# First head's value projections moved from the start of a scan into the end of attention

### What is the reference?

```python
hq, hi, hff, hfb, hgate, aq, ak, av = split_in(h @ w_in)
o_hg, s_f, s_b = hgrn2_mixer(hq, hi, hff, hfb, hgate, lb_fwd, lb_bwd, norm_g, s_fwd0, s_bwd0)
...
    q = heads(jax.nn.silu(hq.astype(f32)))
    v = heads(hi.astype(f32))          # the value projections of the scan
    f = lb + (1.0 - lb) * jax.nn.sigmoid(hf.astype(f32))   # per direction
...
o_att = block_attention(q, k_all, v_all)
y = jnp.concatenate([o_hg, o_att], axis=-1) @ w_out
```

### What does the change do?

The maxima of V, F1 and F0 are taken in attention's units 5 to 7. They go out to memory and come back spread over all partitions; in unit 9 VectorE makes their scales, and in units 10 and 11 ScalarE and VectorE split V and F0. TensorE projects V in units 15 (four tiles), 16 (four) and 17 (one), into score banks that the context units leave free; ScalarE copies them out in three instructions. The scan begins with F0, and splits there Q, F1 and G.

```diff
 class Attention:
+    AHEAD = (0, 1, 2)
+    SPLIT = (0, 2)
+    V_BANKS = (512, 1024, 2048)
+    V_PER = 4
...
+    def spread_ahead(self, sp):
+        count = len(self.AHEAD)
+        flat = self.K.spread[5:5 + count, :].rearrange("j p -> (j p)")
+        sp.wait_ge(self.next_max, count)
+        sp.dma_start(flat.rearrange("(p j) -> p j", j=count), self.K.scan_rmax[:, 0:count]).then_inc(self.max_stored, 16)
+        sp.wait_ge(self.max_stored, 16)
+        sp.dma_start(self.first_rows[:], flat.unsqueeze(0).broadcast_to([P, count * P])).then_inc(self.max_rows, 16)
...
+        def scan_values(u, *tiles):            # TensorE
+            if u < NU - 3:
+                return
+            for i in tiles:
+                if i == 0:
+                    pe.wait_ge(self.ahead_lo, 1)
+                at, n = self.V_BANKS[i // self.V_PER] + (i % self.V_PER) * P, 0
+                for k in range(KT):
+                    for a, w in PASSES:
+                        last = nc.tensor.matmul(self.S5[:, at:at + P], self.K.A[a][:, k, i * P:(i + 1) * P], self.K.scan_w[0][w][:, k, :],
+                                                start=(n == 0), stop=(n == 3 * KT - 1))
+                        n += 1
+                if i % self.V_PER == self.V_PER - 1 or i == NT - 1:
+                    last.then_inc(self.ahead_v, 1)
...
             main(pe, u + 1, 1)
+            if u == NU - 2:
+                scan_values(u, 4)
             turn(u, 2)
             turn(u, 3)
+            if u == NU - 3:
+                scan_values(u, 0)
             main(pe, u + 1, 2)
+            if u == NU - 2:
+                scan_values(u, 5)
             turn(u, 4)
             turn(u, 5)
+            if u == NU - 3:
+                scan_values(u, 1)
             tails(pe, u + 1, 1)
+            if u == NU - 1:
+                scan_values(u, 8)
             values(u, 0)
...
             turn(u, 7)
+            if u == NU - 3:
+                scan_values(u, 2)
...
             main(pe, u + 1, 3)
+            if u == NU - 2:
+                scan_values(u, 6)
...
             self.turn_queries(pe, u + 2)
+            if u == NU - 3:
+                scan_values(u, 3)
...
             inverse_rows(u)
+            if u == NU - 2:
+                scan_values(u, 7)
...
+        def weights_hi(n):                     # ScalarE, in units 10 and 11 after probs_hi(u, 5)
+            b = self.SPLIT[n]
+            act.wait_ge(self.ahead_scaled, 1)
...
+            nc.scalar.activation(K.scan_w[b][0][:], K.scan_raw[:, b], ACT.Copy, scale=self.first_scale[:, b:b + 1]).then_inc(self.ahead_hi, 1)
+        def scan_values(j):                    # ScalarE: 0 in unit 16 after exponents(u + 1, 1); 1 and 2 at its end
+            a, b = self.V_PER * j, min(self.V_PER * (j + 1), NT)
+            act.wait_ge(self.ahead_v, j + 1)
+            act.wait_ge(self.pv, self.first[NU - 2] - 2)
+            nc.scalar.activation(K.scan_v[0][:, a:b, :].rearrange("p t k -> p (t k)"), self.S5[:, self.V_BANKS[j]:self.V_BANKS[j] + (b - a) * P],
+                                 ACT.Copy, scale=self.first_inverse[:, 0:1])
...
-            if u in (12, 13, 14):              # VectorE, at the end of a unit
-                next_weight_max(u - 12)
+            if u in (5, 6, 7):
+                next_weight_max(self.AHEAD[u - 5])
+            elif u == 9:
+                ahead_scales()
+            elif u in (10, 11):
+                weights_lo(u - 10)
             elif u in (16, 17):
                 next_weight_max(u - 13)
 def hgrn_phase(nc, K, place, banks):
...
-            project(0, V_, *range(NT))         # TensorE
             for b in (F0, Q_, F1):
                 project(0, b, 0, 1, 2)
...
-            split(0, V_)                       # ScalarE
-            split(0, F0)
             split(0, Q_)
+            evacuate(0, F0, 0)
             split(0, F1)
-            evacuate(0, V_, *range(NT))
+            evacuate(0, F0, 1)
             split(0, G_)
-            evacuate(0, F0, 0, 1, 2)
+            evacuate(0, F0, 2)
             log_gate(0, 0)
             split(1, V_)
             evacuate(0, Q_, 0, 1, 2)
...
-            split(0, V_)                       # VectorE
+            split(0, Q_)
             link(nc.vector.tensor_scalar(lb[:, 2], lb[:, 1], -1.0, None, ALU.mult))
             columns(0)
-            split(0, F0)
-            split(0, Q_)
             split(0, F1)
             row_max(1, 0, V_, F0, Q_, F1).then_inc(w_max, 1)
             split(0, G_)
```

More of the change, by code:

```diff
@@ L65 @@
 MIX_FEED_AT = MIX_W_AT + 43008
+SCAN_V_AT = 162336
 SCAN_COLS = (HGW, 3 * HGW, 2 * HGW, 0, 4 * HGW)
@@ L1055, in __init__ @@
         self.low, self.rsum, self.rinv = (late(n, [P, 2, HPK]) for n in ("score_min", "prob_sums", "prob_sum_inverse"))
+        self.first_rows = late("first_w_max_rows", [P, len(self.AHEAD) * P])
         assert late.at <= SCAN_RAW_AT
+        self.first_max, self.first_unit, self.first_scale, self.first_inverse = (
+            K.cols[:, C_BMOD + 6 * KT + 8 + i * len(self.AHEAD):C_BMOD + 6 * KT + 8 + (i + 1) * len(self.AHEAD)] for i in range(4))
         self.pt = [[fixed(f"probsT_{i}_{x}", [P, HPK * P], ring_at + 4096 * i + 2048 * n, F32R) for n, x in enumerate(("hi", "lo"))]
@@ L1065, in __init__ @@
         self.next_in, self.next_late, self.next_max = sem("scan_w_loaded"), sem("scan_w_late"), sem("scan_w_max")
+        self.max_stored, self.max_rows, self.ahead_scaled, self.ahead_hi, self.ahead_lo, self.ahead_v = (
+            sem(n) for n in ("scan_w_max_stored", "scan_w_max_rows", "scan_w_scaled", "scan_w_hi", "scan_w_lo", "scan_v_ready"))
         self.tiles = [len(self.keys(u)) for u in range(self.NU)]
@@ L1103, in load_scan_weights @@
             if b == 3:
+                self.spread_ahead(sp)
                 sp.wait_ge(qkv.q_steps, qkv.ROPE * NT)
             sp.dma_start(K.scan_raw[:, b], wv[:, :, SCAN_COLS[b]:SCAN_COLS[b] + P]).then_inc(self.next_in if b < 3 else self.next_late, 16)
+    def spread_ahead(self, sp):
[5 more added lines that the diff above has]
+        sp.dma_start(self.first_rows[:], flat.unsqueeze(0).broadcast_to([P, count * P])).then_inc(self.max_rows, 16)
     def bank_of(self, pe, *x):
@@ L1306, in low_half @@
             nc.scalar.copy(self.lowh[:], self.OB[DH:P, :]).then_inc(self.low_out, 1)
+        def weights_hi(n):
+            b = self.SPLIT[n]
+            act.wait_ge(self.ahead_scaled, 1)
+            act.wait_ge(self.qkv.k_roped, NT // TPC)
+            act.wait_ge(self.qkv.q_steps, 5 * self.qkv.ROPE)
+            nc.scalar.activation(K.scan_w[b][0][:], K.scan_raw[:, b], ACT.Copy, scale=self.first_scale[:, b:b + 1]).then_inc(self.ahead_hi, 1)
[5 more added lines that the diff above has]
+                                 ACT.Copy, scale=self.first_inverse[:, 0:1])
         self.exponents(act, 0, 3)
@@ L1316, in scalar @@
             self.exponents(act, u + 1, 1)
+            if u == NU - 2:
+                scan_values(0)
             probs_hi(u, 4)
             probs_hi(u, 5)
+            if u in (10, 11):
+                weights_hi(u - 10)
             probs_hi(u, 6)
@@ L1330, in scalar @@
             low_half(u)
+            if u == NU - 2:
+                scan_values(1)
+                scan_values(2)
     def keys_lo(self, dve, kv, b):
@@ L1392, in next_weight_max, with ahead_scales, weights_lo @@
             largest(nc, K.scan_rmax[:, b:b + 1], K.scan_raw[:, b].rearrange("p k n -> p (k n)")).then_inc(self.next_max, 1)
+        def ahead_scales():
+            dve.wait_ge(self.max_rows, 16)
+            qkv.link(nc.vector.tensor_reduce(self.first_max, self.first_rows[:].rearrange("p (q j) -> p j q", j=len(self.AHEAD)), AX_X, ALU.max))
+            power_of_two(nc, qkv.link, self.first_max, self.first_unit, self.first_scale)
+            nc.vector.tensor_scalar(self.first_inverse, self.first_unit, K.unit_a[:, 1:2], None, ALU.mult).then_inc(self.ahead_scaled, 1)
+        def weights_lo(n):
+            b = self.SPLIT[n]
+            dve.wait_ge(self.ahead_hi, n + 1)
+            nc.vector.scalar_tensor_tensor(K.scan_w[b][1][:], K.scan_raw[:, b], self.first_scale[:, b:b + 1], K.scan_w[b][0][:],
+                                           ALU.mult, ALU.subtract).then_inc(self.ahead_lo, 1)
         def add_halves(u):
@@ L3287, in hgrn_phase @@
         raw, rmax = K.scan_raw, K.scan_rmax
-        W = [[place(f"scan_w_{s}_{x}", [P, KT, P], F16) for x in ("hi", "lo")] for s in range(5)]
+        W = K.scan_w
+        place.at += 5 * 4096
         wmax, wq = place("scan_w_max", [P, 5]), place("scan_w_unit", [P, 5])
@@ L3311, in hgrn_phase @@
         init.append(place("init_state_1", [P, P]))
-        v = [place(f"scan_v_{i}", [P, NT, P]) for i in range(2)]
+        v = K.scan_v
+        assert place.at == SCAN_V_AT
+        place.at += 8 * TOK
         B.append([place(f"scan_buf_1_{i}", [P, TOK]) for i in range(4)])
@@ L3521, in _ @@
             last.then_inc(w_turned, 1)
+            pe.sem_inc(acc_p, NT)
```

(7 more changed lines are left out.)

### Where does the old version spend its time?

The page is one execution under the profiler, slowest core; times in us unless marked ns, Lnnn a source line. Parts: engine busy times, 40 slices in busy tenths (PEclk is TensorE's granted clock), DMA queues, the critical chain, the costliest instruction groups (busy, mean ns, idle before and its releaser), DMA issues. The chain is left out here.

```text
span 2480.2 us, 39374 instructions
## 1 busy us (share of the span) xinstructions
PE 2336.4 (94%) x15846; PEld 1508.1 (61%) x15846; DVE 1962.3 (79%) x3063; ACT 902.0 (36%) x1480; POOL 615.0 (25%) x466
## 2 busy tenths in 40 slices
PE   7999999999999998999799999799999999999986
PEld 2555555566654587777576766445566666666643
DVE  4799999987677967888658777796877777787787
ACT  2511122123212366777544454623133333323221
POOL 0032224401000132222100010313952223331047
PEclk9999999999999999999899999899999999999998
DMA  8233333311312111000110111322212122222212
GB/s 323 78 118 110 110 113 103 119 60 52 95 49 85 50 60 26 1 1 10 44 50 18 51 39 39 104 66 97 77 52 77 63 70 77 77 77 73 67 36 102
DMA packets 159705, 181.04 MB, mean 73 GB/s; under 512 B 13144, under 2 KB 129828, under 8 KB 158500
## 3 DMA queue, kind: packets, MB, share of 16 engines
q1 hardware_dynamic: 159524, 178.53, 22.6%
HBM read 158.94 MB, written 19.56 MB: 72 GB/s over the span
## 5 line engine op out<-in xcount | busy, mean ns | idle before, releaser
L2285 PE MATMUL psum<-act_hi,ffn_win_hi 128*128 128x384 f16 x1104 | 359.9, 326 | 6.4 <-DVE ffn_win_lo L2815 4.8
L2285 PE MATMUL psum<-act_hi,ffn_win_lo 128*128 128x384 f16 x1104 | 359.9, 326 | 0.0
L2285 PE MATMUL psum<-act_lo,ffn_win_hi 128*128 128x384 f16 x1104 | 359.9, 326 | 0.0
L2331 PE MATMUL psum<-ffn_wout_hi,ffn_h_hi 128*128 128x512 f16 x720 | 273.3, 380 | 8.8 <-DVE Y L2883 6.8
L2883 DVE SCALAR_TENSOR_TENSOR Y<-psum,ffn_h_unit,Y 128x512 f32<-128x512 f32 x306 | 221.0, 749 | 66.7 <-PE psum L2331 65.6
L2331 PE MATMUL psum<-ffn_wout_lo,ffn_h_hi 128*128 128x512 f16 x720 | 272.9, 379 | 0.0
L2331 PE MATMUL psum<-ffn_wout_hi,ffn_h_lo 128*128 128x512 f16 x720 | 272.9, 379 | 0.0
L2580 ACT ACTIVATE ffn_silu<-psum,ffn_win_inverse 128x384 f32<-128x384 f32 x72 | 41.5, 577 | 485.9 <-PE psum L2285 483.9
L2555 ACT ACTIVATE ffn_win_hi<-ffn_win_raw,ffn_win_scale 128x2048 f16<-128x2048 f32 x44 | 87.8, 1996 | 219.4 <-POOL ffn_win_raw L2082 118.8
L2285 PEld LDWEIGHTS psum<-act_hi,ffn_win_hi 128*128 128x128 f16 x1104 | 108.0, 98 | 78.1 <-DVE ffn_win_lo L2815 5.5
L2285 PEld LDWEIGHTS psum<-act_hi,ffn_win_lo 128*128 128x128 f16 x1104 | 108.0, 98 | 71.4
(11 more groups left out here) (442 smaller groups left out, 5901.4 us busy)
## 6 DMA issues: line engine op xcount, KB each, us to landing
ffn_win_raw<-in_w_in SPq DMA_DIRECT2D x88, 512.0 KB, 5.2
w_mod_columns<-in_w_mod_columns SPq DMA_DIRECT2D x56, 512.0 KB, 3.3
ffn_wout_raw<-in_w_out SPq DMA_DIRECT2D x44, 512.0 KB, 4.4
scan_w_raw<-in_w_mix SPq DMA_DIRECT2D x20, 512.0 KB, 4.4
x_after<-Y SPq DMA_DIRECT2D x18, 512.0 KB, 6.8
w_mod<-in_w_mod SPq DMA_DIRECT2D x8, 1024.0 KB, 9.9
mixout_residual<-x_after SPq DMA_DIRECT2D x9, 512.0 KB, 3.4
residual_piece<-x_after SPq DMA_DIRECT2D x18, 256.0 KB, 2.7
```

The lines of the kernel that those rows point to most:

```text
L2285: last = nc.tensor.matmul(bank[:, 0:CH], win[b][w][:, half, k, :], K.A[a][:, k, c * CH:(c + 1) * CH], start=(n == 0), stop=(n == 3 * KT - 1))
L2331: last = nc.tensor.matmul(py[m % 3], h[a][:, b, t * P:(t + 1) * P], wout[w][:, b, 0, half * 512:(half + 1) * 512], start=(n == 0), stop=(n ...
```

### How long did it take before?

| What | Before |
|---|---|
| time, median of 3 | 2483.3 us |
| profiled execution, span | 2480.2 us |
| TensorE matmul busy | 2336.4 us (94%) |
| VectorE, ScalarE, GpSimd busy | 1962.3 us (79%), 902.0 us (36%), 615.0 us (25%) |
| granted TensorE clock in 40 slices | 9 in all but two slices, which show 8 |
| scan's first products of V, then of F0 | from 1230.7 us, from 1245.2 us |

### Faster or slower?

The kernel needs nearly the same time, 0.41% more.

The kernel after took 2493.16 us (median of 4 runs, 2491.67 to 2497.01) against 2483.89 us before in the same runs: slower by 9.3 us, a ratio of 1.0041 with a 95% interval of 1.0029 to 1.0053. The ratio is worked out from the single runs and is not the quotient of the two medians, which is 1.0037. The profiled execution after has a span of 2491.8 us.

What follows compares the result with a forecast made beforehand. TensorE looked like the bound at the scan's start. Attention's +9 us (+3, about +3.7, +2.5) less 4 us gained in the scan made +5 us: 2488.5 us predicted, range 2479 to 2494, chance of slower 0.45.

Steps and rivals of the forecast that it cites:

- forecast 4 us: Start of the scan: 14.5 us of value projections leave, most not kept; first keys turned near 1276 to 1278, not 1280.4.
- the prediction left them in place: Start of the scan: the next head's scales do not move and are out at 1257.5 us.
- the further waits that it put between the later units: Start of the scan: after about 1260 us TensorE does four more 3.9 us units, waiting for ScalarE between them.
- forecast +6.7 us: Attention's end: V's tiles, 1.33 us each, cost +3 in the last full unit and about +3.7 among context units.
- the ninth: Context units: the ninth tile of V, 1.33 us of TensorE, hides in a wait.
- forecast +2.5 us: Attention's middle: two splits on ScalarE (1.14 us each), two on VectorE (1.28), scales (about 1.7), against 1 to 2 us slack.
- let the moved maxima cancel: Attention: the maxima moved to other units add nothing to the sum.

### Why was the prediction right in direction and too low in size?

**The measured outcome and its cause.** The kernel became 9.3 us slower (2493.16 against 2483.89 us, ratio 1.0041, interval 1.0029 to 1.0053), because attention pays more for the moved work than the scan gives back. Attention grew by 12.1 us: 4.9 us in its middle units and 7.2 us in its last ones. The start of the scan shortened by only 4.2 us, though 14.5 us of value projections had left it.

**Why the scan gave back so little (forecast 4 us, measured 4.2).** The prediction said that ScalarE would hold Q's two PSUM banks until the next head's scales, and that TensorE would wait from 1249 to 1260 us on the clock of the kernel before. The trace after has just that: TensorE idle for 10.08 us until ScalarE empties Q, and ScalarE idle for 11.50 us until VectorE's scales. Counted from the scan's first instruction on the lower bounds, the wait runs from 1249.1 to 1259.1 us of that clock. Two details differ: the scales came 1.6 us sooner on it, where the prediction left them in place, and the further waits that it put between the later units did not come. With VectorE's gates and products put ahead of these scales, and ScalarE's splits of the next head behind the evacuations, the scan's start fell from 54.44 to 45.58 us, and the kernel took 2482.99 us, as fast as before the change (ratio 0.9995, interval 0.9986 to 1.0004). Moving ScalarE's split alone gave only 0.6 us, since the wait passed to the evacuation of the next block. So the order of the lists held the gain back, not TensorE; VectorE's list alone was not run. In the kernel before the same lists had cost nothing here, since TensorE was busy for all of the 49.76 us from V's first product to the end of the last forget projection.

**V's products among the last units (forecast +6.7 us, measured +7.2).** The prediction charged four tiles of V in the last full unit and four among the context units, at 1.33 us of TensorE each less some waiting time, and let the ninth hide in a wait. The stretches between the sums of the last units grew from 10.89 to 14.63 us and from 4.51 to 8.00 us. With one eighth of the products, and all else in place, they were 11.13 and 4.51 us: the price is TensorE's own time. The tile that cost nothing was the first one, not the ninth: it ran at the end of the unit before these two, which took 14.67 us after and 14.66 before. Three and a half tiles (4.7 us) stood in the first stretch, where TensorE had been idle for 1.1 us, and cost 3.7; four and a half (6.0 us) stood in the second, where it had been idle for 2.5 us, and cost 3.5. So V's products used up nearly all of TensorE's idle time there (it is now busy for 14.30 of 14.63 and for 8.00 of 8.00 us), and what did not fit is the price.

**The step that failed: the middle units (forecast +2.5 us, measured +4.9).** The prediction put two splits each on ScalarE and VectorE, and the scales, into units where TensorE had one to two us of slack in 20; it let this slack take up part of them, and let the moved maxima cancel. Neither held: what the moved work delays is VectorE's next step in the unit, and TensorE waits for that. The timelines show why; first VectorE and TensorE of the kernel before in a plain unit, then of the kernel after in unit 5, and TensorE at the same step in its units 9 and 10.

```profile
1045.80 1.49 DVE L1359 TENSOR_REDUCE score_min<-psum 128x1 f32<-128x1280 f32 x1 [1.08 <-PE psum L1143]
1047.21 1.28 DVE L1379 TENSOR_TENSOR probsT_lo<-psum,probsT_hi 128x512 fp32r<-128x512 f32 x2
1047.95 0.66 PE L1186 MATMUL psum<-ident,probs 128*128 128x128 f32 x4
```

```profile
1046.77 1.49 DVE L1433 TENSOR_REDUCE score_min<-psum 128x1 f32<-128x1280 f32 x1 [1.06 <-PE psum L1163]
1048.18 1.21 DVE L128 TENSOR_REDUCE act_units<-scan_w_raw 128x1 f32<-128x1024 f32 x1
1049.30 1.28 DVE L1453 TENSOR_TENSOR probsT_lo<-psum,probsT_hi 128x512 fp32r<-128x512 f32 x2
1050.04 0.66 PE L1206 MATMUL psum<-ident,probs 128*128 128x128 f32 x4 [1.11 <-DVE probsT_lo L1453]
...
1119.21 0.66 PE L1206 MATMUL psum<-ident,probs 128*128 128x128 f32 x4 [1.44 <-DVE probsT_lo L1453]
...
1136.77 0.66 PE L1206 MATMUL psum<-ident,probs 128*128 128x128 f32 x4 [1.19 <-DVE probsT_lo L1453]
```

Before, VectorE goes from the minimum straight to the low parts of the probabilities, and TensorE turns the next ones without a wait. After, a maximum of 1.21 us stands between, and TensorE waits 1.11 us for the low parts: a unit of 16.36 us becomes 17.49. The splits made units 10 and 11 longer by 1.2 us each (2.4), the scales made unit 9 longer by 1.4. There VectorE's part stands in the same place, and TensorE waits 1.44 us behind the scales and 1.19 behind a split's low part. ScalarE's high part (1.14 us) added no such wait: in unit 10 it took up ScalarE's own idle time at another step, which fell from 1.24 us (unit 12) to 0.20. The maxima did not cancel, because the old place was cheaper: of the three in units 12 to 14 the last cost nothing (14.66 us, and the same with the maximum moved away and V put back in the scan). All three cost in units 5 to 7, which makes +1.1. With V put back in the scan, and the middle as in the changed kernel, these prices stayed and the kernel took 2486.7 us against 2484.38 (ratio 1.001, interval 1.0002 to 1.0019).

**The sum.** Middle +4.9, V +7.2, scan -4.2: 8.0 us (added before rounding), where the prediction had +2.5, +6.7 and -4, that is 5.2. The middle units are thus the largest part of what it lacked, 2.4 us. The interval of the ratio spans 7.2 to 13.2 us (0.0029 and 0.0053 of 2483.89), so 8.0 lies in it. What the median has above that, 1.3 us, stays open: no cause was shown for it.

### What carries over to other kernels?

When work leaves a stage, follow each other engine's list to the next thing that it waits for: freed time is kept only if no list puts the first consumer behind later work, here the next head's scales. Price work moved into a loop by the chain it stands in, not by busy shares: a maximum of 1.21 us put between two steps of the loop lengthened it by 1.13 us, though VectorE was busy for only 13.4 of the unit's 16.4 us. TensorE's idle time in the two stretches at the end could be filled, but only to its size: of the 10.7 us of products that stood there, 7.2 had to be paid. Look for a place where the loop has a real gap, such as the last but one full unit, where the same maximum was free.

### What was not expected of the hardware?

Near the end of the program a VectorE operation on 128 x 2 values took 0.23 us in the kernel before and 2.41 us in the kernel after. The timelines, first before, then after, with the GpSimd operation beside it:

```profile
2450.43 0.23 DVE L3095 TENSOR_SCALAR ffn_chunk_factor<-ffn_last_wout_unit,ffn_chunk_scale 128x2 f32<-128x2 f32 x1
2450.48 2.40 POOL L1850 TENSOR_TENSOR Y<-Y,ffn_residual 128x1024 f32<-128x1024 f32 x1
```

```profile
2459.83 2.41 DVE L3185 TENSOR_SCALAR ffn_chunk_factor<-ffn_last_wout_unit,ffn_chunk_scale 128x2 f32<-128x2 f32 x1
2459.87 2.34 POOL L1940 TENSOR_TENSOR Y<-Y,ffn_residual 128x1024 f32<-128x1024 f32 x1
```

In both a GpSimd operation starts within 0.05 us of it; in the second the VectorE operation ends only when that one does (2462.24 and 2462.21 us). The long form also stood in the profiles with V put back in the scan and with both lists changed (2.41 us each), the short form in those with one eighth of V's products and with ScalarE's split alone moved (0.23 us). From the start of this operation to the end of the program it was 29.76 us before and 32.00 after. So 2.2 us of the difference between the two profiled spans (2480.2 and 2491.8 us) come from a near tie of two engines; how often it falls which way in the timed runs is not shown. Two earlier operations of the same line took 1.74 and 1.64 us even in the kernel before: each started while a GpSimd operation ran, and ended within 0.03 us of its end. The Trainium skill, page "SBUF — State Buffer", section "SBUF: two separate sides", says that VectorE and GpSimd share a pair of ports as an exclusive lock: a GpSimd operation, or a VectorE operation in a two-port mode or (against a GpSimd operation that reads SBUF, the memory on the chip) with two inputs in SBUF, holds the pair for its whole length if it starts first, and the other blocks. The trace agrees with a block that lasts until the GpSimd operation's end. It does not show the lock itself, nor which of these kinds the VectorE operation is, and in the near tie the VectorE operation, which waited, is recorded as the first to start, by 0.04 us.
